# Two output projections whose first weight piece is split into high and low halves at other places of the instruction streams

### Which function is being tuned?

```python
# sparse layer (dsa): per head, masked softmax over the selected keys
o_lat = softmax(q_abs . c_kv + bias) @ c_kv          # 8 heads x 4 query tiles = 32 items
o = einsum('bthc,chd->bthd', o_lat, w_uv)            # "o_up", one head of 128 columns at a time
x = x + o @ a_w_o                                    # project("d_o")
x = x + square(relu(rmsnorm(x) @ w_up)) @ w_down
# last layer (nsa): selected and window branch for each head, added to the compressed one
o = g0 * o_cmp + g1 * o_slc + g2 * o_win             # 8 heads x 4 query tiles = 32 units
x = x + o @ b_w_o                                    # project("n_o")
x = x + square(relu(rmsnorm(x) @ w_up)) @ w_down
```

### What does the change do?

The first weight piece of both projections gets places of its own for both halves, in parts of `arena` that are free at that time. Its high half is made by ScalarE at step 26 of 37 of the sparse attention, and at step 24 of 35 of the last one; its low half by VectorE at step 27 and at step 25. In the last layer four of the eight head rests (tiles 0, 4, 1, 5) are made inside the attention, at steps 28, 29, 33 and 34, and TensorE takes the tiles of all eight pieces in the order 0, 4, 1, 5, 2, 3, 6, 7. The wait of ScalarE for the last sparse item moves from the first piece to the second. Nothing else is changed; the amount of arithmetic is the same.

```diff
+        first_hi = {"d_o": at_place("first_sparse_out_high", [P, PIECE], arena_start + 4 * 10752),
+                    "n_o": at_place("first_last_out_high", [P, PIECE], arena_start + 4 * 4096)}
+        first_lo = {"d_o": at_place("first_sparse_out_low", [P, PIECE], arena_start + 4 * 14848),
+                    "n_o": at_place("first_last_out_low", [P, PIECE], arena_start + 4 * 5120)}
...
         def proj_high_half(name, p):
+            if name in first_hi and p == 0:
+                return first_hi[name][:, :].rearrange("p (k n) -> p k n", k=KD)
...
         def proj_low_half(name, p):
+            if name in first_lo and p == 0:
+                return first_lo[name][:, :].rearrange("p (k n) -> p k n", k=KD)
...
+        def output_tiles(name):
+            return (0, 4, 1, 5, 2, 3, 6, 7) if name == "n_o" else range(KD)
...
-                    for k in range(KD):
+                    for n, k in enumerate(output_tiles(name)):
                         if p == 0:
-                            pe.wait_ge(s_hlo, OPERAND_BASE[name] + k + 1)
+                            pe.wait_ge(s_hlo, OPERAND_BASE[name] + n + 1)
                         last = three(psum(g)[:, :], high[:, k, :], low[:, k, :], operand(hid_hi, k),
-                                     operand(hid_lo, k), k == 0, k == KD - 1)
+                                     operand(hid_lo, k), n == 0, n == KD - 1)
...
             def heads_up(s):
+                if s == ITEMS - 6:
+                    proj_weights_high("d_o", 0)
...
             dsa_attention(heads_up)
-            act.wait_ge(mm_done, done(G[("dsa", "V", ITEMS - 1)]))
-            proj_weights_high("d_o", 0)
             g_read(act, G[("o_up", H - 1)])
             operand_high(KD - 1, o_dsa[:, KD - 1, :])
+            act.wait_ge(mm_done, done(G[("dsa", "V", ITEMS - 1)]))
             proj_weights_high("d_o", 1)
...
             def head_high(s):
+                if s == UNITS["nsa"] - 8:
+                    proj_weights_high("n_o", 0)
...
             pair_attention("nsa", nsa_rest)
-            proj_weights_high("n_o", 0)
             head_high(UNITS["nsa"] + 4)
...
             def heads_low(s):
+                if s == ITEMS - 5:
+                    proj_weights_low("d_o", 0)
...
-            proj_weights_low("d_o", 0)
             operand_low("d_o", KD - 1, o_dsa[:, KD - 1, :])
...
-            pair_attention("nsa")
-            proj_weights_low("n_o", 0)
-            for j in range(KD):
+            def first_output_low(s):
+                units = UNITS["nsa"]
+                if s == units - 7:
+                    proj_weights_low("n_o", 0)
+                if s in (units - 4, units - 3):
+                    j = output_tiles("n_o")[s - units + 4]
+                    operand_low("n_o", j, o_n[:, j, :])
+                if s in (units + 1, units + 2):
+                    j = output_tiles("n_o")[s - units + 1]
+                    if s == units + 1:
+                        dve.wait_ge(mm_done, done(G[("nsa", "S", units - 1)] + 1))
+                    operand_low("n_o", j, o_n[:, j, :])
+
+            pair_attention("nsa", first_output_low)
+            for j in output_tiles("n_o")[4:]:
                 operand_low("n_o", j, o_n[:, j, :])
             proj_weights_low("n_o", 1)
             project("n_o", until=KD)
```

More of the change, by code:

```diff
@@ L2686, in dsa_attention, with pair_attention @@
                     after(s)
-            def pair_attention(kind):
+            def pair_attention(kind, after=None):
                 base, scale, units = PAIR_BASE[kind], PAIR_SCALE[kind], UNITS[kind]
@@ L2727, in pair_attention @@
                                           ALU.add).then_inc(freed[g % BANKS], 1)
+                    if after is not None:
+                        after(s)
             def add_to_x(g, j, it=0, gate=None):
```

### What does the profiler show before the change?

How to read it: one execution, slowest core, us unless ns; L and a number is a source line. 1 busy time by engine, 2 the same in 40 slices (tenths; PEclk the granted TensorE clock), 3 DMA queues, 4 the chain that set the end, 5 groups by cost and what they waited for, 6 DMA issues and landing times.

```text
span 2056.6 us, 23960 instructions
## 1 busy us (share of the span) xinstructions
PE 1958.2 (95%) x9103; PEld 1356.3 (66%) x9103; DVE 989.2 (48%) x1884; ACT 662.7 (32%) x1239; POOL 158.3 (8%) x169
## 2 busy tenths in 40 slices
PE   7999899986999999988999999999999999999998
PEld 3478577563333334445788888878777778888886
DVE  6573645342122122584464555545256656545554
ACT  2662721140111112358332222232326633222222
POOL 1000000021111110214100000010000020000001
PEclk9999999997999999999999999999998999999999
DMA  9545143546999786110222232322430022232211
GB/s 327 193 123 205 42 168 118 198 168 234 419 389 356 282 336 244 41 42 18 99 89 82 91 115 82 109 96 82 171 132 22 1 82 82 82 110 95 82 41 42
DMA packets 104872, 292.56 MB, mean 142 GB/s; under 512 B 13445, under 2 KB 24403, under 8 KB 91712
## 3 DMA queue, kind: packets, MB, share of 16 engines
q1 hardware_dynamic: 92352, 266.60, 35.1%
q0 software_dynamic: 11408, 22.27, 3.5%
q10 hardware_dynamic: 1008, 2.29, 0.3%
HBM read 331.22 MB, written 24.69 MB: 173 GB/s over the span
## 4 chain that ended last, share of the span: by engine, by line
PE 86%; DVE 8%; ACT 2%; DMA 2%; issue 1%; POOL 1%; ACTq 0%; DVEq 0%; SPq 0%; POOLq 0%
PE bank L1403 17%; PE bank L1405 17%; PE bank L1404 17%; PE bank L1787 8%; PE bank L1320 5%; PE bank L1813 4%; PE bank L1362 3%; PE bank L1388 2%; PE bank L1374 2%; PE bank L1843 1%; PE bank L1607 1%; PE bank L1771 1%; DVE top L3280 1%; PE bank L1394 1%; DVE hT L3281 1%
## 5 line engine op out<-in xcount | busy, mean ns | idle before, releaser
L3171 DVE TENSOR_TENSOR weights_low<-weight_ring,weights_high 128x1024 fp32r<-128x1024 f32 x128 | 161.2, 1260 | 269.6 <-ACT weights_high L2271 269.6
L1405 PE MATMUL bank<-hidden_high,weights_low 128*128 128x512 f32 x704 | 274.8, 390 | 0.0
L1403 PE MATMUL bank<-hidden_high,weights_high 128*128 128x512 f32 x640 | 250.0, 391 | 6.0 <-DVE weights_low L2740 3.8
L1404 PE MATMUL bank<-hidden_low,weights_high 128*128 128x512 f32 x640 | 249.7, 390 | 0.0
L2271 ACT ACTIVATE weights_high<-weight_ring 128x1024 fp32r<-128x1024 f32 x128 | 135.6, 1060 | 324.2 <-PE bank L1405 324.2
L1403 PE MATMUL bank<-normed_high,weights_high 128*128 128x512 f32 x512 | 201.5, 394 | 3.9 <-DVE weights_low L3171 3.9
L1405 PE MATMUL bank<-normed_high,weights_low 128*128 128x512 f32 x512 | 200.7, 392 | 0.0
L1404 PE MATMUL bank<-normed_low,weights_high 128*128 128x512 f32 x512 | 200.7, 392 | 0.0
L1787 PE MATMUL bank<-weight_ring,arena 128*64 128x512 f32 x464 | 174.3, 606 | 4.3 <-issue 2.4
L1405 PEld LDWEIGHTS bank<-hidden_high,weights_low 128*128 128x128 f32 x704 | 132.5, 188 | 27.7
L1403 PEld LDWEIGHTS bank<-hidden_high,weights_high 128*128 128x128 f32 x640 | 120.6, 188 | 31.8 <-DVE weights_low L2740 7.0
(11 more groups left out here) (560 smaller groups left out, 3490.6 us busy)
## 6 DMA issues: line engine op xcount, KB each, us to landing
weight_ring<-in_w_up SPq DMA_DIRECT2D x16, 2048.0 KB, 8.8
weight_ring<-in_w_down SPq DMA_DIRECT2D x16, 2048.0 KB, 7.8
weight_ring<-in_w_gate SPq DMA_DIRECT2D x29, 1024.0 KB
weight_ring<-in_w_up SPq DMA_DIRECT2D x29, 1024.0 KB
weight_ring<-in_w_ada SPq DMA_DIRECT2D x12, 2048.0 KB, 12.0
weight_ring<-in_w_down SPq DMA_DIRECT2D x19, 1024.0 KB
hT<-in_w_down SPq DMA_DIRECT2D x19, 1024.0 KB
weight_ring<-in_w_in SPq DMA_DIRECT2D x7, 2048.0 KB, 14.4
```

The lines of the kernel that those rows point to most:

```text
L1403: pe.matmul(dst, high, rhs_high, start=first, stop=False)
L1404: pe.matmul(dst, high, rhs_low, start=False, stop=False)
L1405: return pe.matmul(dst, low, rhs_high, start=False, stop=last)
L3171: dve.tensor_tensor(piece_half(w_lo, ch, q), piece_of(ch, q), piece_half(w_hi, ch, q).bitcast(F32), ALU.subtract).then_inc(s_wlo, 1)
```

### How long did it take before?

| | before |
|---|---|
| time, median of 3 runs | 2060.79 us |
| span of the profiled execution | 2056.6 us |
| TensorE busy | 1958.2 us (95%) |
| VectorE busy | 989.2 us (48%) |
| ScalarE busy | 662.7 us (32%) |
| TensorE's share of the chain that ended last | 86% |
| split of one weight piece: ScalarE, VectorE (mean) | 1060 ns, 1226 ns |

### Faster or slower?

About level: a run takes 0.39% less time than it did.

| | before | after |
|---|---|---|
| time, median of 6 runs each | 2063.86 us (2059.36 to 2068.5) | 2052.43 us (2049.25 to 2057.16) |
| ratio after / before, 95% interval | | 0.9961 [0.9945, 0.9978] |
| span of the profiled execution | 2056.6 us | 2050.3 us |
| TensorE busy | 1958.2 us (95%) | 1958.5 us (96%) |

A forecast was written before the change was run, and what follows sets the result against it. TensorE was taken to set the time around the change. Gains of 3.8 + 1.3 + 2.2 = 7.3 us less 1.3 us of new waits gave net 6.0 us: 2054.8 us predicted, range 2051.0 to 2058.5.

The forecast's parts named there:

- TensorE stands still only at the two seams: Around the change: TensorE is busy through both attentions and projections, idle only where it waits for the first weight piece's split.
- The whole idle at the sparse seam goes (3.8 us): Between sparse attention and its projection: all 3.77 us of idle go; the last head's rest is needed only 4.7 us later.
- The clock loss behind that idle goes too (1.3 us): Behind the sparse seam, 977 to 981 us: clock 0.57 cost 6 matmuls of 0.224 us, 1.3 us, which go too.
- The idle at the last seam goes (2.2 us): Between last attention and its projection: 2.21 us idle goes, as four rests and the piece are ready or nearly so.
- The moved splits cost 1.3 us inside the attentions: Inside both attention pipelines: most of the moved splits fits in idle engine time; new waits estimated at 1.3 us in all.
- Strongest way to slower: a delayed pipeline that lowers the clock: Attention pipelines: inserted split delays steps, idle lowers clock; 18 us lost against 7 won, 2072 us; slower by over 0.5%: 0.04.

### Why was the prediction right in its mechanism, and which term was mis-sized?

The main cause of the gain is that TensorE no longer stands still between an attention and the projection behind it (a seam). At the sparse seam the 3.77 us of waiting for the low half of the first weight piece are gone, with the 4 us at a granted clock of 0.57 that followed; from the last value matmul of the attention to the first matmul of the MLP it is 48.3 us instead of 54.0, 5.7 us less. At the last seam the 2.21 us are gone, 2.45 us from start to start. That is 8.1 us, for a measured ratio of 0.9961 [0.9945, 0.9978], about 8 us (4.5 to 11.4). With TensorE made to wait again for 4.22 us at the sparse seam, and every split left at its new place, the granted clock was 0.61 behind the wait and that stretch took 54.3 us again.

- *TensorE stands still only at the two seams.* This was wrong for the sparse attention: there it waits 17 times for the probabilities that ScalarE makes, 11.9 us in all before the change and 12.3 us after.
- *The whole idle at the sparse seam goes (3.8 us).* Right, slightly small: from the start of the last head matmuls to the start of the projection it was 6.51 us and is 2.18, 4.33 us less. The last head's rest is made in time, as it is the eighth tile that needs it.
- *The clock loss behind that idle goes too (1.3 us).* Right: 5.7 - 4.33 leaves 1.4 us. The granted clock was 0.57 over 4 us and is 1.00.
- *The idle at the last seam goes (2.2 us).* Right, 2.45 us. The weight piece and the first head rest had stood one behind the other on VectorE: with the piece moved but the rests left behind the attention, 1.07 us of idle remained.
- *The moved splits cost 1.3 us inside the attentions.* This term was too large. The sparse attention took 69.7 us instead of 69.4 from the first score to the last value matmul, the last one 86.9 us in both, with waits of TensorE of 0.9 us instead of 0.6. The prediction took part of a split for the path because a step's chain passes through both engines. Of the 1.05 us that ScalarE spends on the high half in the sparse attention about 0.3 us came through, as TensorE waits 0.43 us for ScalarE right behind it and no longer 0.15 us in the step after.
- *Strongest way to slower: a delayed pipeline that lowers the clock.* It did not come: the granted clock over 25 us shortly before the last seam was 1.00 in both kernels, and in the two parts of the sparse attention it was 0.88 and 1.00 in both. Its price of some 18 us was worked out from no measured row.

The forecast was 2054.8 us, 6.0 us below the 2060.79 measured then, and the median is 2052.43; the kernel before, measured again with it, took 2063.86. By the traces the seams less their costs make 8.1 - 0.3 = 7.8 us; of the 1.8 us above the forecast gain of 6.0 us 1.0 is the overestimated cost and 0.8 the two idles, which were taken a little small. Effects of the clock at waits that the change leaves as they are come on top, and the prediction had none of them: each of the two MLPs is 0.55 us shorter, and the end of the kernel 1.5 us longer. That they nearly cancel is luck; with them the traces give 7.4 us. What the measured times differ beyond that can be scatter of stretches that the change does not touch: over six executions of it and its variants the time from the start to the sparse attention lay between 899.8 and 906.2 us. In the two profiled executions 6.3 us are left: the 7.4 us, less the 1.4 us by which that first stretch was longer after the change, and 0.3 us more that nothing here explains. With only the sparse layer changed the ratio was 0.9982 [0.9971, 0.9993], and with only the last layer changed 0.9989 [0.9978, 1.0]; the second interval reaches 1, so that the last layer has a share of the gain is shown by the trace and not by the times alone.

### What carries over to other kernels?

Where the busiest engine waits once at a border between two stages, look for the chain of small preparations that ends there, and ask which of them needs nothing from the stage before: a weight split needs only the weights and a free place, so it can be made in an idle moment of a pipeline step. Order the consumer's tiles so that those ready first are taken first, and the last one has the length of all others to arrive. Count the clock behind an idle as part of its price, and read the gain of a few microseconds from the stretch itself, not from a span whose other parts scatter as much.

### What did the runs show of the hardware?

The same idle did not always cost the same clock. Ahead of the last projection TensorE stood still for 2.21 us in the kernel before and in the kernel with only the sparse part changed, behind the same value matmuls; behind it the granted clock was 1.00 in one and 0.57 over 4 us in the other, with 18 and 11 matmuls. The Trainium skill, TensorE: Matmul & The Clock Gate, Part 1 (the HAM clock gate), says that the number of matmuls at the low clock when a kernel starts differs between runs of the same kernel. The two traces here are of two kernels, so they do not test that; they show that even whether the clock falls at all behind an idle of the same length differs.

The clock behind a later wait went with the seam. At the start of each MLP, 46 to 47 us behind the start of the projection, TensorE waits 2.0 us for the low half of a weight piece, in all six traces. For the last layer, before and after (columns as in the earlier trace rows):

```profile
1690.25:1694.25 4.00, 4.00 (x11) 3.12 (x12) 3.56 (x4) 0.41 (x1) 1.08 (x1) 0.57 1.01 372
```

```profile
1682.98:1686.98 4.00, 4.00 (x17) 3.30 (x18) 3.57 (x4) 0.40 (x1) 1.09 (x1) 1.00 1.03 370
```

In both layers and all six traces the clock behind this wait was 0.57 to 0.62 over 4 us where TensorE had stood still at the seam ahead, and 1.00 where it had not. From its first up matmul to its last down matmul the last MLP took 350.1 us at the low clock and 349.6 at the full one (2040.4 - 1690.25 and 2032.6 - 1682.98 for the kernels before and after), and the sparse one differs by about as much (1330.8 - 1024.1 = 306.7 us before and 1326.2 - 1020.1 = 306.1 us after, from its first to its last up matmul). What ties the clock at this wait to the seam is not shown.

The price can also turn up where nothing was changed. Behind the last MLP, where TensorE waits for 1.27 us and then for about 1.1 us in both kernels, 21 transposes took 2.51 us before and 3.97 us after; the stretch after reads:

```profile
2036.80:2040.80 4.00, 4.00 (x24) 4.00 (x24) 1.53 (x4) 0.00 (x0) 0.00 (x0) 0.62 0.00 0
```

The clock was 0.62 there, and 1.00 before the change; that is the 1.5 us by which the last stretch is longer. In the six traces these 21 transposes took 3.85 to 4.13 us in the three without an idle at the last seam and 2.51 us in the other three, so the loss may belong to the change; the cause stays open.

The low half of the sparse piece took 1.34 us of VectorE inside the attention, where it took 1.23 us behind it.
